# Attention of layer 0: pairs of heads for latent and for context tokens in turn, instead of all latent pairs first

## The chip, the core and the metric

One core of one Trainium2 chip runs the whole two-layer network in one launch. The metric is the device time of that launch in microseconds (us); lower is better. The engines are named as the profile does: PE is TensorE (matrix multiply; PEld its weight loads), DVE is VectorE, ACT is ScalarE, POOL is GpSimd, SP is SyncE, which here issues the weight transfers.

## The reference

Two layers work on 256 latent tokens and 256 context tokens. Each has three token mixers (a short convolution, neighbourhood attention with 6 heads, window attention with 6 query heads over 2 key heads), a gated merge, and a mixture of experts. What matters here is the attention. A latent query sees latent and context keys in one softmax, a context query only context keys, and layer 1 needs no context output:

```python
def token_mixers(h, hc, w_in, conv_w, rpb, sink, w_branch, w_o, row, col, need_ctx):
    ...
    y_b = neighbourhood_attn(heads(nq, H_NA), heads(nk, H_NA), heads(nv, H_NA), cnk, cnv, rpb)
    y_c = window_attn(axial_rope(heads(wq, H_Q), row, col), axial_rope(heads(wk, H_KV), row, col),
                      heads(wv, H_KV), cwk, cwv, sink)
    ...
    yc_b = ctx_attn(heads(cnq, H_NA), cnk, cnv, None)
    yc_c = ctx_attn(heads(cwq, H_Q), cwk, cwv, sink)
```

Each is softmax(scale * q k^T + bias or mask, and a sink logit in the window family) times v, with a head dimension of 64.

## The kernel before

The kernel is written by hand for each engine: every engine runs its own instruction stream in the order in which the code emits it, and semaphores tie the streams together. No scheduler reorders anything.

The attention of a layer is a software pipeline over the list `STEPS[l]`. A step is one head for 256 queries, either of the latent tokens (score matrix 256 x 512: latent keys, then context keys) or of the context tokens (256 x 256). Steps come in pairs that share score banks, the output bank and the PV matmuls. Layer 0 has 24 steps: 12 latent, then 12 context; layer 1 has the 12 latent ones only. In both, the neighbourhood heads ("na") come first, then the window heads ("win"). For step s the work is:

- PE, line 1006: scores. Part 0 is against latent keys (latent steps only), part 1 against context keys; 4 matmuls for each part and step, 8 for a pair.
- DVE, line 1885: scale and bias or mask of part 0 into `S` (latent only). ACT, line 1492: copy and scale of part 1 into `S` (both kinds). Line 1889 writes the sink (win only).
- DVE, line 1916: the row maximum (`negmax`), over 512 columns for latent rows, 256 for context rows, in two query blocks.
- ACT, line 1474: the exponential with its sum, two instructions and two reads of the accumulator.
- DVE, lines 1907 and 1909: reciprocal of the sum, then two multiplications, after which the step's probabilities are ready.
- PE, line 1021: transposes, 8 for a latent step, 4 for a context step. DVE line 1901 and ACT line 1483 each copy half of the result to `PT`.
- PE, line 1036: the product with v, once a pair, 16 matmuls (latent) or 8 (context); ACT line 1500 copies it out.

PE also works off one chunk of the modulation matrix (line 865, 16 matmuls) in each pair of layer 0, and two in most pairs of layer 1; after every fourth chunk DVE adds its bias (lines 1692 and 1696). The weights of these chunks and of the gates behind the attention stream through a ring of 6 slots of 1 MB, filled by SP in a fixed order.

In the loop of PE over s the order is written out by hand. With s odd, step s + 1 opens the next pair, s - 1 is the first step of the current pair, and s - 3 opens the pair before it:

```python
                    if s % 2:
                        if s + 2 < n:
                            scores(l, s + 1, 0)
                        if 0 <= s - 3 < n:
                            attend(l, s - 3)
                    if 0 <= s - 1 < n:
                        turn_p(l, s - 1)
                    if s % 2 and s + 2 < n:
                        scores(l, s + 1, 1)
                    if 0 <= s - 1 < n:
                        for i in mod_chunks(l, s - 1):
                            mod(*MOD_IN[l][i // 4], i % 4)
```

In its loop over s, DVE does in this order: part 0 of s (and the sink), a modulation bias where due, the copy of s - 2, the multiplication of s - 1, the maximum of s. ACT does: the exponential of s - 1, the copy of s - 2, part 1 of s, and at even s the output copy of the pair that began with s - 4.

Of the kernel before, what the change touches and what calls it, by code (L numbers as in the profile page):

```python
# [21 lines left out]
SEQ, CTX, DEPTH = 256, 256, 2  # L22
# [215 lines left out]
def steps(l):  # L238

    heads = [("na", h) for h in range(H_NA)] + [("win", g * 3 + h) for h in range(H_Q // H_KV) for g in range(H_KV)]  # L240
    return [(family, h, on_ctx) for on_ctx in ((False, True) if l < DEPTH - 1 else (False,)) for family, h in heads]


STEPS = [steps(l) for l in range(DEPTH)]
STEP0 = [0, len(STEPS[0])]
QT = [4, 2]
# [2083 lines left out]
```

How the kernel before makes its waits and increments, by code:

```python
        def landed(eng, key, i=None):  # L518
            j = AT[key]
            eng.wait_ge(loaded[j % SLOTS], lin(i, LOADED[j], 16 * 3 * UNROLL // SLOTS))
# [89 lines left out]
        @block.sync  # L610
# [12 lines left out]
            def load(j, i=None, e=None):  # L623
                kind, l, c = STREAM[j]
                dst = chunk(STREAM[j])
                if j >= SLOTS:
                    sp.wait_ge(*released(STREAM[j - SLOTS], i))
                done = loaded[j % SLOTS]
                if kind == "mod":
                    sec, j2 = divmod(c, 4)
# [39 lines left out]
            for tt in range(4):  # L671
                rows = t["x" if tt < 2 else "ctx"][0]
                sp.dma_start(X[:, tt, :], rows[tt % 2 * P:(tt % 2 + 1) * P, :]).then_inc(x_in[tt], 16)
            j = 0
            for l in range(DEPTH):
                if l:
                    for tt in range(QT[0]):
                        sp.wait_ge(got_in[tt], 32)
                first = AT[("eg", l, 6)]
                while j < first:
                    load(j)
# [11 lines left out]
                last = AT[("ed", l, NE - 1)]  # L696
                while j <= last:
                    load(j)
                    j += 1
                sp.wait_ge(meta_ready, l + 1)
                n_spill = sp.value_load(meta[0:1, 0:1], min_val=0, max_val=SPILL[l])
                with sp.If(n_spill > 0):
# [15 lines left out]
            def link(ins):  # L719
                seq[0] += 1
                ins.then_inc(pool_seq, 1)
                pool.wait_ge(pool_seq, seq[0])
# [546 lines left out]
            def spill(l):  # L1269
                pe.wait_ge(meta_ready, l + 1)
```

## Time and profile before

| what | value |
|---|---|
| time, median of 3 runs | 1422.01 us (1418.68 to 1424.83) |
| the profiled execution | 1418.55 us, of which the span on the core is 1416.9 us |
| PE busy over the span | 1210.5 us, 85% |
| DVE / ACT / POOL busy | 648.4 / 436.8 / 137.9 us |
| latent part of layer 0's attention | 157.9 to 212.05 us: PE busy 45.10, DVE 43.83, ACT 34.90 us; granted clock 0.94 |
| context part of it | 212.05 to 248.8 us: PE busy 27.24, DVE 23.92, ACT 24.57 us; granted clock 1.00 |

The two parts of the attention take 54.15 and 36.75 us; they are bounded by the first score matmul, the first product with v that nothing of the latent scores precedes any more, and the first matmul of the gates. The granted clock is that of PE as a share of full speed, averaged over a stretch; busy times are those inside a stretch, and a matmul's end is modelled.

### The profile page before, as it was taken

To read this page: it belongs to the slowest core of one execution; us is meant where nothing else is said; L and a number is where in the kernel's file an instruction comes from. 1 tells how busy PE (TensorE), PEld (TensorE's weight loads), DVE (VectorE), ACT (ScalarE), POOL (GpSimd) and SP (SyncE) were. 2 spreads that over 40 slices of the span, in tenths; PEclk is the share of its full clock that TensorE was granted. 3 is DMA by queue.
4 is the path that set the end of the run, shared out by engine and by line. 5 is a ranking of instruction groups with operands and counts; after the bars stand their busy time and mean duration, and the time that the engine had idled before them with its cause. 6 is when DMAs were issued, how large, how long until landed. Compare 5 with 4: busy or idle time off the path is not lost.

```text
span 1416.9 us, 22231 instructions
## 1 busy us (share of the span) xinstructions
PE 1210.5 (85%) x8870; PEld 916.4 (65%) x8870; DVE 648.4 (46%) x1461; ACT 436.8 (31%) x1025; POOL 137.9 (10%) x175
## 2 busy tenths in 40 slices
PE   4999887999998979899888379998998688887872
PEld 2788754888888756556565169956998554554540
DVE  1545686354445583222221285586777543232223
ACT  2533466433343430001000274266666300000001
POOL 1510000111103401000000201000111100000001
PEclk9899999999999989999999769999999899999996
DMA  9952245322323679999999674257554479999994
GB/s 349 322 171 70 82 149 180 118 89 90 113 96 120 217 263 370 371 417 411 413 405 417 231 222 149 99 173 241 183 185 154 170 312 419 421 423 423 422 423 168
DMA packets 128927, 356.03 MB, mean 251 GB/s; under 512 B 20456, under 2 KB 82144, under 8 KB 104256
## 3 DMA queue, kind: packets, MB, share of 16 engines
q1 hardware_dynamic: 116560, 317.68, 60.2%
q0 software_dynamic: 6528, 18.59, 4.2%
q10 hardware_dynamic: 5744, 18.43, 3.3%
q8 instruction: 66, 1.08, 0.3%
q14 instruction: 29, 0.24, 0.1%
HBM read 332.62 MB, written 22.06 MB: 250 GB/s over the span
## 4 chain that ended last, share of the span: by engine, by line
PE 71%; DMA 11%; DVE 9%; issue 4%; ACT 2%; another core or an unknown queue 1%; SPq 0%; POOL 0%; DVEq 0%; POOLq 0%; ACTq 0%
PE banks L925 32%; PE banks L1154 13%; PE banks L1168 7%; PE banks L1146 5%; DMA ring<-in_w_e_up 4%; PE banks L1093 4%; DMA ring<-in_w_e_down 4%; PE banks L865 2%; PE banks L1021 2%; DMA ring<-in_w_mod 2%; PE banks L1036 2%; PE banks L1006 2%; PE banks L1118 1%; DVE att L1901 1%
## 5 line engine op out<-in xcount | busy, mean ns | idle before, releaser
L1815 DVE TENSOR_TENSOR w_lo<-ring,w_hi 128x256 fp32r<-128x256 f32 x480 | 222.7, 474 | 238.8 <-ACT w_hi L1447 237.7
L1447 ACT ACTIVATE w_hi<-ring 128x256 fp32r<-128x256 f32 x480 | 197.4, 416 | 301.4 <-PE banks L925 252.4
L1154 PE MATMUL banks<-ring,arena 128*64 128x256 f32 x2048 | 236.8, 386 | 45.5 <-issue 19.8
L1154 PEld LDWEIGHTS banks<-ring,arena 128*64 128x64 f32 x2048 | 158.9, 139 | 114.4 <-issue 40.1
L925 PE MATMUL banks<-h_hi,w_hi 128*128 128x512 f32 (+1 forms) x640 | 221.7, 346 | 5.8 <-DVE h_lo L1746 4.4
L925 PE MATMUL banks<-h_lo,w_hi 128*128 128x512 f32 (+1 forms) x640 | 220.2, 344 | 0.0
L925 PE MATMUL banks<-h_hi,w_lo 128*128 128x512 f32 (+1 forms) x640 | 220.0, 344 | 0.0
L1168 PE MATMUL banks<-ring,att 128*64 128x512 f32 x512 | 120.3, 612 | 25.9 <-issue 15.1
L925 PEld LDWEIGHTS banks<-h_hi,w_hi 128*128 128x128 f32 x640 | 122.8, 192 | 22.3 <-ACT arena L1418 4.7
L925 PEld LDWEIGHTS banks<-h_hi,w_lo 128*128 128x128 f32 x640 | 122.8, 192 | 14.0
L925 PEld LDWEIGHTS banks<-h_lo,w_hi 128*128 128x128 f32 x640 | 122.9, 192 | 13.7
L1569 ACT ACTIVATE arena<-banks 128x256 f32<-128x256 f32 x32 | 12.3, 383 | 325.7 <-PE banks L1154 325.7
L2149 DVE TENSOR_TENSOR arena<-arena,banks 128x256 f32<-128x256 f32 x32 | 13.5, 422 | 208.6 <-PE banks L1154 208.6
L925 PE MATMUL banks<-w_hi,h_hi 128*128 128x256 f32 x320 | 93.5, 292 | 9.4 <-DVE w_lo L1815 9.2
L1168 PEld LDWEIGHTS banks<-ring,att 128*64 128x64 f32 x512 | 38.0, 139 | 89.6 <-issue 77.7
L925 PE MATMUL banks<-w_hi,h_lo 128*128 128x256 f32 x320 | 91.7, 287 | 0.0
L925 PE MATMUL banks<-w_lo,h_hi 128*128 128x256 f32 x320 | 91.6, 286 | 0.0
L1146 PE MATMUL banks<-att_r,h_hi 128*128 128x256 f32 x336 | 85.4, 293 | 0.0
L1146 PE MATMUL banks<-att_r,h_lo 128*128 128x256 f32 x336 | 81.2, 280 | 0.0
L1146 PEld LDWEIGHTS banks<-att_r,h_hi 128*128 128x128 f32 x336 | 63.4, 189 | 16.7 <-issue 16.7
L925 PEld LDWEIGHTS banks<-w_hi,h_hi 128*128 128x128 f32 x320 | 62.5, 195 | 12.3 <-DVE w_lo L1815 11.1
L865 PE MATMUL banks<-ring,cond 128*32 128x256 f32 x768 | 53.5, 412 | 18.5 <-DMA ring<-in_w_mod 18.0
(228 smaller groups left out, 1562.2 us busy)
## 6 DMA issues: line engine op xcount, KB each, us to landing
ring<-in_w_e_gate SPq DMA_DIRECT2D x64, 1024.0 KB, 9.5
ring<-in_w_e_up SPq DMA_DIRECT2D x64, 1024.0 KB, 9.6
ring<-in_w_e_down SPq DMA_DIRECT2D x64, 1024.0 KB, 10.1
ring<-in_w_mod SPq DMA_DIRECT2D x48, 1024.0 KB, 5.2
ring<-in_w_in SPq DMA_DIRECT2D x38, 1024.0 KB, 5.5
expert_rows<-arena ACTq DMA_DIRECT2D x32, 512.0 KB, 8.4
ring<-in_w_o SPq DMA_DIRECT2D x8, 1024.0 KB, 5.1
ring<-in_w_branch SPq DMA_DIRECT2D x8, 640.0 KB, 4.9
```

The source lines that it names most:

```text
L865: ins = mm(banks[32 * q:32 * q + 32, mod_bank(l, sec), 0:CW], cond32[:, 2 * j2 + k, :], w[:, k, q * CW:(q + 1) * CW], start=j2 == 0 and k ...
L925: ins = mm(out_ap, a, b, start=k == 0 and p_ == 0, stop=k == KD - 1 and p_ == 2)
L1006: ins = mm(banks[:, 2 * e + part, b * SEQ:(b + 1) * SEQ], arena[p0:p0 + HD, tn, q0 + b * P:q0 + (b + 1) * P], arena[p0:p0 + HD, kt, part * ...
L1021: ins = turn(banks[:, 4 + b, q * P:(q + 1) * P], S[s % 3][:, b, q * P:(q + 1) * P], ident)
L1036: ins = mm(banks[HD * e:HD * e + HD, O_BANK, 0:2 * P], vals[:, t0 + q, v0:v0 + HD], PT[e][:, q, :], start=q == 0, stop=q == n - 1)
L1093: ins = mm(outs[half], wt, y, start=k == BRANCH[b][0] and p_ == 0, stop=k == BRANCH[b][-1] and p_ == 2)
L1118: ins = mm(banks[0:NR, 0, 0:n], w_router[:, k, :], hT[k][:, 0:n], start=k == 0, stop=k == KD - 1)
L1146: ins = mm(out, h[:, tt, k * P:(k + 1) * P], picked[:, tt, :], start=tt == 0 and h is th_hi, stop=tt == QT[l] - 1 and h is th_lo)
L1154: ins = mm(banks[e * CAP:(e + 1) * CAP, bank, 0:DE], x[:, k, e * CAP:(e + 1) * CAP], w[:, k * DE:(k + 1) * DE], start=k == 0, stop=k == KD ...
L1168: ins = mm(banks[e * CAP:(e + 1) * CAP, Y_BANK + half, :], rows[:, k, e * CAP:(e + 1) * CAP], w[:, k * D + half * 512:k * D + half * 512 + ...
L1447: fn(w_hi[:, u % AHEAD, :, :], chunk(key)[:, q * KU:(q + 1) * KU, :], ACT.Copy).then_inc(w_hi_ready, 1)
L1815: v.tensor_tensor(w_lo[:, u % AHEAD, :, :], chunk(key)[:, q * KU:(q + 1) * KU, :], w_hi[:, u % AHEAD, :, :].bitcast(F32), ALU.subtract).th ...
```

## The change

`steps(l)` lists, for each pair of heads, the pair for latent tokens and right behind it the same pair for context tokens. Everything else of the program is as it was: the same instructions, the same buffers, the same waits (they count steps and latent steps in the new order). Layer 1 has no context steps, so its list is as before. All lines behind the function move down by 2.

```diff
 def steps(l):
 
     heads = [("na", h) for h in range(H_NA)] + [("win", g * 3 + h) for h in range(H_Q // H_KV) for g in range(H_KV)]
-    return [(family, h, on_ctx) for on_ctx in ((False, True) if l < DEPTH - 1 else (False,)) for family, h in heads]
+    pairs = [heads[n:n + 2] for n in range(0, len(heads), 2)]
+    streams = (False, True) if l < DEPTH - 1 else (False,)
+    return [(family, h, on_ctx) for pair in pairs for on_ctx in streams for family, h in pair]
```

On PE, in the middle of the latent part before, one pair's turn of the loop reads as follows. L1021 are transposes, L865 the modulation chunk, L1006 scores (the first are those against latent keys, the second those against context keys), L1036 the product with v.

```order
L1021 MATMUL banks<-consts,att 128x128 x8
L865 MATMUL banks<-ring,cond 32x256 x8
L1006 MATMUL banks<-arena 128x256 x4
L1036 MATMUL banks<-att,arena 64x256 x8
L1021 MATMUL banks<-consts,att 128x128 x8
L1006 MATMUL banks<-arena 128x256 x4
```

The order counts the instructions of a merged row in its own way; its x4 of scores are the 8 matmuls of a pair in the profile, its x8 of L1036 the 16. In the changed kernel (lines 2 higher) two turns of the loop, around the third and fourth pairs, read:

```order
L1038 MATMUL banks<-att,arena 64x256 x4
L1023 MATMUL banks<-consts,att 128x128 x8
L1008 MATMUL banks<-arena 128x256 x4
L1023 MATMUL banks<-consts,att 128x128 x8
L867 MATMUL banks<-ring,cond 32x256 x8
L1008 MATMUL banks<-arena 128x256 x4
L1038 MATMUL banks<-att,arena 64x256 x8
L1023 MATMUL banks<-consts,att 128x128 x4
L1008 MATMUL banks<-arena 128x256 x4
L1023 MATMUL banks<-consts,att 128x128 x4
L867 MATMUL banks<-ring,cond 32x256 x8
```

The long product with v (x8, of the latent pair) and the latent-key scores that stand just ahead of it now stand between the long transposes of the latent pair and the short ones (x4) of the context pair; the short product (x4) stands ahead of the long transposes.

On DVE, before, each latent step has one turn of this form (L1885 part 0, L1901 copy of the transposed step s - 2, L1909 multiplication of s - 1, L1916 maximum of s):

```order
L1885 SCALAR_TENSOR_TENSOR att<-banks,strip 128x256 x2
L1901 COPY att<-banks 128x4x128
L1907 RECIPROCAL rsum<-esum 128x2
L1909 TENSOR_SCALAR att<-att,rsum 128x512 x2
L1916 TENSOR_REDUCE negmax<-att 128x2
```

In the changed kernel the second step of a latent pair and the first of the context pair behind it read:

```order
L1887 SCALAR_TENSOR_TENSOR att<-banks,strip 128x256 x2
L1903 COPY att<-banks 128x2x128
L1909 RECIPROCAL rsum<-esum 128x2
L1911 TENSOR_SCALAR att<-att,rsum 128x512 x2
L1918 TENSOR_REDUCE negmax<-att 128x2
L1903 COPY att<-banks 128x4x128
```

A latent step's part 0 and multiplication now share a turn with the short copy of a context step, and the long copy of a latent step (128x4x128) opens the turn of a context step, which has no part 0.

## Rows read from the trace of the kernel before

**Rows 1.** Timeline, one turn of latent pairs: start us, us, engine, line, what

```profile
184.61 0.88 DVE L1909 TENSOR_SCALAR att<-att,rsum 128x512 f32<-128x512 f32 x2
...
185.55 1.09 PE L1021 MATMUL banks<-consts,att 128*128 128x128 f32 x8 [0.76 <-DVE att L1909]
...
186.70 0.72 ACT L1474 ACTIVATE att<-att,negmax 128x513 f32<-128x513 f32 x1 [1.02 <-DVE negmax L1916]
...
188.13 0.57 ACT L1483 ACTIVATE att<-banks 128x512 f32<-128x512 f32 x1
...
188.46 0.88 DVE L1909 TENSOR_SCALAR att<-att,rsum 128x512 f32<-128x512 f32 x2
...
188.80 1.95 PE L1036 MATMUL banks<-att,arena 128*64 128x256 f32 x16
189.25 1.22 DVE L1916 TENSOR_REDUCE negmax<-att 128x2 f32<-128x1026 f32 x1
...
190.50 0.72 ACT L1474 ACTIVATE att<-att,negmax 128x513 f32<-128x513 f32 x1 [1.32 <-DVE negmax L1916]
190.68 1.09 PE L1021 MATMUL banks<-consts,att 128*128 128x128 f32 x8
...
191.70 1.13 PE L1006 MATMUL banks<-arena 64*128 64x256 f32 x8
...
192.87 0.60 ACT L1492 ACTIVATE att<-banks 128x512 f32<-128x512 f32 x1 [0.36 <-PE banks L1006]
...
193.50 1.22 DVE L1916 TENSOR_REDUCE negmax<-att 128x2 f32<-128x1026 f32 x1
...
194.75 0.73 ACT L1474 ACTIVATE att<-att,negmax 128x513 f32<-128x513 f32 x1 [1.02 <-DVE negmax L1916]
```

**Rows 2.** Timeline, one turn of context pairs

```profile
234.38 0.51 ACT L1474 ACTIVATE att<-att,negmax 128x257 f32<-128x257 f32 x1 [0.48 <-DVE negmax L1916]
...
235.39 0.36 ACT L1483 ACTIVATE att<-banks 128x256 f32<-128x256 f32 x1
...
235.85 1.08 PE L1036 MATMUL banks<-att,arena 128*64 128x256 f32 x8 [0.78 <-issue]
...
236.86 0.66 PE L1021 MATMUL banks<-consts,att 128*128 128x128 f32 x4
...
237.45 1.13 PE L1006 MATMUL banks<-arena 64*128 64x256 f32 x8
...
238.61 0.60 ACT L1492 ACTIVATE att<-banks 128x512 f32<-128x512 f32 x1 [0.27 <-PE banks L1006]
...
239.24 0.69 DVE L1916 TENSOR_REDUCE negmax<-att 128x2 f32<-128x514 f32 x1 [0.31 <-ACT att L1492]
...
239.96 0.51 ACT L1474 ACTIVATE att<-att,negmax 128x257 f32<-128x257 f32 x1 [0.48 <-DVE negmax L1916]
```

**Rows 3.** Timeline of PE in layer 1, transposes to product with v

```profile
948.88 1.09 PE L1021 MATMUL banks<-consts,att 128*128 128x128 f32 x8
...
950.90 1.13 PE L1006 MATMUL banks<-arena 64*128 64x256 f32 x8
951.96 1.95 PE L1036 MATMUL banks<-att,arena 128*64 128x256 f32 x16
```

**Rows 4.** Timeline, the start of layer 0's attention: PE's third score group, ACT's fifth exponential

```profile
162.66 2.08 PE L1006 MATMUL banks<-arena 64*128 64x256 f32 x8 [2.72 <-DVE att L1885]
...
178.65 0.72 ACT L1474 ACTIVATE att<-att,negmax 128x512 f32<-128x512 f32 x1 [1.01 <-DVE negmax L1916]
```

**Rows 5.** Busy times by stretch: PE, PEld, DVE, ACT, POOL, clock, DMA, GB/s

```profile
164.00:166.00 2.00, 2.00 (x10) 1.35 (x8) 2.00 (x5) 0.29 (x1) 0.00 (x0) 0.50 0.00 0
```

**Rows 6.** Timeline, PE's last transposes of layer 0's attention

```profile
244.56 0.66 PE L1021 MATMUL banks<-consts,att 128*128 128x128 f32 x4 [1.47 <-DVE att L1909]
```

**Rows 7.** Timeline of PE in the experts of layer 1, two gaps of like length

```profile
1171.30 5.35 PE L1168 MATMUL banks<-ring,att 128*64 128x512 f32 x16 [2.02 <-issue]
...
1203.58 3.65 PE L1168 MATMUL banks<-ring,att 128*64 128x512 f32 x16 [1.95 <-DMA ring<-in_w_e_down]
```

## The prediction

> **What bounds the kernel now.** I read the busy shares first (PE 85%), then the timeline of all engines between 158 and 249 us, the one place that the change touches. There no engine is full: PE works 45 of 54 us in the latent part and 27 of 37 in the context part. So the stretch is a loop of waits, and I looked for the loop by following each instruction back to what it waited for.
>
> For a latent pair it runs thus, start to start [rows 1]: the exponential of the pair's first step at 186.70; ACT's next instruction, the copy of the last transposes, at 188.13 (1.43); the product with v of the pair before at 188.80 (0.67); transposes 190.68 (1.88); context-key scores 191.70 (1.02); their copy by ACT 192.87 (1.17); maximum 193.50 (0.63); next exponential 194.75 (1.25). Sum 8.05 us, the pair's period. The context pairs run round the same loop [rows 2]: 1.01 + 0.46 + 1.01 + 0.59 + 1.16 + 0.63 + 0.72 = 5.58 us. Call it loop A. In layer 1 two modulation chunks are worked off in such a pair and PE stands almost gapless [rows 3], so PE's own sum cannot be far below 8.05 there; in layer 0 it has slack in either part.
>
> A second path couples the same instructions, call it path B: exponential, multiplication, maximum, exponential, step after step, without PE. For a latent step: from 186.70 to the multiplication 188.46 is 1.76, to the maximum 189.25 0.79, to the second exponential 190.50 1.25, together 3.80 [rows 1]. Two such steps are 7.60, less than 8.05, so path B hides behind loop A among latent pairs.
>
> **What the change removes, adds and moves.** Nothing is added or removed: each instruction, transfer and wait stays, the sum of loop A over a latent and a context pair stays 8.05 + 5.58 = 13.63 us, since each of its terms comes once in either order. SP's loads keep their order; a chunk is worked off each pair as before. What moves is which terms stand between the same two meeting points. I split the period at the exponential of each pair's first step.
>
> *Half 1, from the latent pair's first exponential to the context pair's.* Loop A now carries a short product (context pair before) and a short maximum: 1.43 + 0.46 + 1.01 + 1.02 + 1.17 + 0.63 + 0.72 = 6.44. Path B still has two latent steps: 3.80, then 1.76 + 0.79 + 0.72 (a context maximum ends it [rows 2]) = 3.27, together 7.07. So path B sets this half, 7.07 instead of 6.44.
>
> *Half 2, back to the next latent exponential.* Loop A alone would give 1.01 + 0.67 + 1.88 + 0.59 + 1.16 + 0.63 + 1.25 = 7.19; the product would start at 7.07 + 1.68 = 8.75 from the latent exponential. But PE must first finish what is queued: the second latent transposes wait for path B. Their multiplication starts at 3.80 + 1.76 = 5.56, the transposes 0.94 later (184.61 to 185.55 [rows 1]), at 6.50. Behind them stand the chunk, the latent-key scores of the next pair and only then the product; in layer 1, where nothing interrupts that chain, transposes to product take 951.96 - 948.88 = 3.08 [rows 3]. The product starts at 9.58, 0.83 later than loop A allows. Then 1.88 + 0.59 + 1.16 + 0.63 + 1.25 = 5.51 to the next latent exponential, at 15.09.
>
> So a latent and a context pair take 15.09 instead of 13.63 us, **+1.46**. I checked the other waits against this layout: the multiplication of the first context step must wait for DVE's copy of the second latent step, whose transposes begin at 6.50, and is done about 9.1, ahead of its transposes at 11.46; buffers and banks are free earlier in each case. The modulation biases (0.42 us each, 3 of them) fall into DVE's waits for the exponential, as does the sink. The waits that grow: PE idles some 1.4 us ahead of the second latent transposes and some 1.9 us ahead of the short product, and DVE waits for transposes.
>
> *The start.* There PE idles 2.72 us waiting for DVE and then runs eight score matmuls in 2.08 instead of 1.13 us [rows 1, 4]; the granted clock is 0.50, the 1.2 GHz level, in the stretch from 164 to 166 [rows 5]. After the change this score group is not there (the second pair is a context pair), so PE idles until the first transposes, and I let it run at the low level about as long. The fifth exponential (first of the second latent pair) waits for transposes, chunk and latent-key scores as above and comes at about 178.0, against 178.65 before [rows 4]; 177.3 if the clock is back at once.
>
> *The end.* The sixth latent pair's exponential comes four periods later, at 178.0 + 60.4 + about 0.2 for a bias add (the second has two instructions) = 238.6. Behind it no further latent scores stand ahead of the product, which starts at 8.75; transposes at 10.63; the last ones wait for copy and multiplication, some 2.0 behind, at 12.6. That is 251.2, where they stood at 244.56 before [rows 6]: **+6.6 us**. The chunk, last product and gates follow as they did. Nothing behind absorbs it: the gates' weights depend on ring slots freed by chunks, which move with the stretch; layer 1 and the experts do not change.
>
> Sum against the profiled execution: 1418.55 + 6.6 = 1425.2. Its time lies 3.5 us under the median of the runs, so against the median 1422.0 + 6.6 = **1428.6 us**. The unknown parts: the gap between scores and product (1.06, or up to 1.2 if a wait is checked late) is worth up to +0.6 over four periods, the start -0.7 to +0.7: own range 1427 to 1430.
>
> **Rivals.** *PE's clock falls at the new gaps.* The new 1.9 us gap comes in each period, with one of 1.4 us 3 us behind it. For it: after a 2.02 us gap sixteen matmuls took 5.35 us, after one of 1.95 us 3.65 [rows 7], so the new gap lies at the edge, and a 2.72 us one did bring the low level [rows 4, 5]. Each fall costs about the 1.70 that those rows differ by, as the short product, long transposes and scores stand on loop A. With one to five falls: +1.7 to +8.5 on top, 1430 to 1437; likeliest five or so if they occur at all, 1437. This would follow the Trainium skill, page "TensorE: Matmul & The Clock Gate", section "HAM oscillation — how this bites in real kernels": a wait between bursts of matmuls can drop the clock, so that each burst starts cold, every time round. By that rule the sum would be 1437; the rows of this case show both outcomes at this length.
>
> *No coupling.* If path B is shorter than its rows say, because DVE's waits in them are not needed, loop A holds throughout and the time is 13.63 a period: 1422, within 0.5 us. It decides if the second latent transposes start by 8.75 - 3.08 = 5.67 instead of 6.50. Against: 3.80 + 1.76 + 0.94 are back-to-back dependent instructions.
>
> *Faster: PE's wait fills up.* If the order allowed context work into the latent part's waits, so that only PE's instructions counted, their start-to-start sum for both pairs is 1.01 + 1.02 + 1.14 + 2.02 (long transposes and chunk) + 1.06 + 1.88 + 0.59 + 1.16 + 1.6 (short ones and chunk) = 11.5 us, 2.1 less a period, and about -10 us in all: 1412. It would decide once the exponential of a step came ready before PE needed it. Against: all streams keep their fixed depth, and loop A's sum of 13.63 has every term in either order. I leave it a small chance, above all for the unforeseen.
>
> **How the numbers follow.** Forecast (paths cross, clock stays) 0.55; clock falls 0.20; no coupling 0.17; faster 0.08. A measurement of this kernel tells about 0.5%, 7.1 us, from no change. The forecast of +6.6 lies just inside, so its own runs of luck put 0.25 above and 0.30 inside; the clock rival is all above (one fall or more), no coupling is inside. Slower 0.46, same 0.46, faster 0.08. The range leaves out the faster rival and the worst of the clock: 1421 to 1438.
>
> **What would show it.** Starts of first exponentials of latent pairs 15.1 us apart (13.6 by no coupling), context ones about 7.1 behind each; PE idle 1.4 us ahead of the second latent transposes; scores directly followed by the long product with no wait; PE's 1.9 us gap ahead of the short product, and granted clock 1.00 behind it. The attention ends near 255.4 in place of 248.8. I am wrong if the long product still waits for ACT's copy (path B shorter), if score matmuls behind a gap take 2 us (clock), or if the gates or a later stage begin with a different wait for a transfer.

## The result and the profile after

The changed kernel takes 1429.82 us (median of 7 runs, 1427.35 to 1433.06), the kernel before 1423.01 us (7 runs, 1418.68 to 1425.30). The ratio given with the runs, which is not that of the two medians, is 1.0065, with a 95% interval of 1.004 to 1.009: 9.2 us, or 5.7 to 12.8. The medians lie 6.8 us apart. The kernel is slower either way, and the interval holds the forecast +6.6. The forecast time was 1428.6 us, on a median before of 1422.01 us from three runs; over seven runs it is 1.0 us higher.

The head of the profile after, busy us by engine, shows the same number of instructions on each of the five engines (one record more in all) and the same busy times on DVE, ACT and POOL to within 1.2 us. PE's is 7.6 us longer, but only 0.8 of it lie in the attention (73.18 us busy from 159.33 to 257.35, against 72.34 before); the rest comes from stages that the change does not touch:

```profile
span 1425.9 us, 22232 instructions
...
PE 1218.1 (85%) x8870; PEld 920.0 (65%) x8870; DVE 648.7 (45%) x1461; ACT 437.4 (31%) x1025; POOL 139.1 (10%) x175
```

The span grew by 9.0 us between the two profiled executions. The attention of layer 0 begins at 159.33 instead of 157.94 us (1.4 us of it lie ahead of anything changed), lasts 93.76 instead of 86.62 us from the first score matmul to the last transposes (+7.1), and what follows takes 1172.8 instead of 1172.3 us.

One full period in the timeline of the changed kernel, start us, us, engine, line (2 above those of before), what; it answers to [rows 1, 2]:

```profile
194.96 0.72 ACT L1476 ACTIVATE att<-att,negmax 128x512 f32<-128x512 f32 x1 [1.01 <-DVE negmax L1918]
...
196.72 0.88 DVE L1911 TENSOR_SCALAR att<-att,rsum 128x512 f32<-128x512 f32 x2
...
196.85 1.08 PE L1038 MATMUL banks<-att,arena 128*64 128x256 f32 x8 [1.96 <-DVE att L1903]
197.52 1.21 DVE L1918 TENSOR_REDUCE negmax<-att 128x2 f32<-128x1024 f32 x1
...
198.76 0.72 ACT L1476 ACTIVATE att<-att,negmax 128x512 f32<-128x512 f32 x1 [1.52 <-DVE negmax L1918]
...
200.52 0.88 DVE L1911 TENSOR_SCALAR att<-att,rsum 128x512 f32<-128x512 f32 x2
...
201.32 0.68 DVE L1918 TENSOR_REDUCE negmax<-att 128x2 f32<-128x512 f32 x1
...
201.46 1.10 PE L1023 MATMUL banks<-consts,att 128*128 128x128 f32 x8 [1.44 <-DVE att L1911]
202.03 0.51 ACT L1476 ACTIVATE att<-att,negmax 128x256 f32<-128x256 f32 x1 [0.51 <-DVE negmax L1918]
...
202.49 1.07 PE L867 MATMUL banks<-ring,cond 128*32 128x256 f32 x16
...
203.03 0.58 ACT L1485 ACTIVATE att<-banks 128x512 f32<-128x512 f32 x1
...
203.49 1.13 PE L1008 MATMUL banks<-arena 64*128 64x256 f32 x8
...
204.55 1.95 PE L1038 MATMUL banks<-att,arena 128*64 128x256 f32 x16
...
206.43 0.66 PE L1023 MATMUL banks<-consts,att 128*128 128x128 f32 x4
207.01 1.13 PE L1008 MATMUL banks<-arena 64*128 64x256 f32 x8
...
208.18 0.60 ACT L1494 ACTIVATE att<-banks 128x512 f32<-128x512 f32 x1 [0.67 <-PE banks L1008]
...
208.81 1.22 DVE L1918 TENSOR_REDUCE negmax<-att 128x2 f32<-128x1026 f32 x1 [0.49 <-ACT att L1494]
...
210.07 0.72 ACT L1476 ACTIVATE att<-att,negmax 128x513 f32<-128x513 f32 x1 [1.02 <-DVE negmax L1918]
```

Read it by the two paths. Half 1 runs from 194.96 to 202.03, 7.07 us, and its steps are those of path B: multiplication at +1.76, maximum at +2.56, second exponential at +3.80, multiplication at +5.56, the short maximum at +6.36, context exponential at +7.07. PE meanwhile waits 1.96 us ahead of the short product and 1.44 us ahead of the second long transposes. Half 2 runs to 210.07, 8.04 us: ACT has begun the copy that the long product needs at 203.03, and could have released it about 0.67 later, at 203.70; but the product starts at 204.55, right behind the scores, with no wait of its own. PE's queue was late, by 0.85 us. The period is 15.11 us.

The low clock appeared once inside the loop. The busy times of two stretches of the changed kernel (us, PE, PEld, DVE, ACT, POOL, granted clock, DMA share, GB/s):

```profile
182.00:184.00 2.00, 2.00 (x11) 1.44 (x8) 1.10 (x1) 0.86 (x3) 0.00 (x0) 0.50 0.85 346
...
196.00:211.00 15.00, 11.52 (x104) 7.08 (x104) 10.84 (x27) 9.33 (x27) 2.60 (x4) 1.00 0.60 210
```

0.50 is the 1.2 GHz level, 1.00 the 2.4 GHz level. In front of the first stretch PE had idled 1.97 us; the short product and the transposes behind the gap run at the low level:

```profile
181.22 1.41 PE L1038 MATMUL banks<-att,arena 128*64 128x256 f32 x8 [1.97 <-DVE att L1903]
182.56 1.97 PE L1023 MATMUL banks<-consts,att 128*128 128x128 f32 x8
...
184.63 0.69 DVE L1903 COPY att<-banks 128x512 f32<-128x512 f32 x1 [1.53 <-PE banks L1023]
```

### The profile page after: what moved, and what is told of

Its sections match the earlier page's. It is cut to its first block, busy times and chain, and to the rows that moved or that the text cites. A ratio compares the mean times of both kernels' runs of the same rounds, so it can differ in the third digit from the quotient of the medians.

```text
span 1425.9 us, 22232 instructions
## 1 busy us (share of the span) xinstructions
PE 1218.1 (85%) x8870; PEld 920.0 (65%) x8870; DVE 648.7 (45%) x1461; ACT 437.4 (31%) x1025; POOL 139.1 (10%) x175
## 4 chain that ended last, share of the span: by engine, by line
PE 71%; DMA 12%; DVE 9%; issue 4%; ACT 2%; another core or an unknown queue 1%; SPq 0%; POOL 0%; DVEq 0%; POOLq 0%; ACTq 0%
PE banks L927 32%; PE banks L1156 12%; PE banks L1170 7%; DMA ring<-in_w_e_up 5%; DMA ring<-in_w_e_down 5%; PE banks L1148 4%; PE banks L1095 4%; PE banks L1023 2%; PE banks L1038 2%; PE banks L867 2%; PE banks L1008 2%; DMA ring<-in_w_in 1%; DMA ring<-in_w_mod 1%; PE banks L1120 1%; DVE att L1911 1%
## 5 line engine op out<-in xcount | busy, mean ns | idle before, releaser
L927 PEld LDWEIGHTS banks<-w_hi,h_hi 128*128 128x128 f32 x320 | 63.6, 199 | 12.6 <-DVE w_lo L1817 11.4
```

What stands on the lines that cost most here:

```text
L927: ins = mm(out_ap, a, b, start=k == 0 and p_ == 0, stop=k == KD - 1 and p_ == 2)
```

## The experiments

Ten runs followed, of nine further kernels and of the changed one again. For each I read the starts of the first exponential of every pair; the difference from a latent pair to the context pair behind it is half 1, back to a latent pair half 2. Among like pairs there is one period. Stage is the time from the first score matmul of layer 0's attention to its last transposes, rest what the span holds behind these.

| kernel | ratio to before (95%) | stage, us | rest, us | halves or periods, us |
|---|---|---|---|---|
| before | 1 | 86.62 | 1172.3 | latent 8.05, context 5.57 |
| changed | 1.0065 (1.004 to 1.009) | 93.76 | 1172.8 | 7.07 + 8.04; once 8.02 + 7.60 |
| changed, again | 1.0065 (1.0041 to 1.0088) | 94.58 | 1172.5 | 7.06 + 8.03; 8.02 + 7.76, 8.02 + 7.91, 8.14 + 7.27 |
| blocks of two pairs | 1.0021 (0.9998 to 1.0044) | 86.55 | 1176.5 | 7.60, 7.51, 6.66, 6.16 |
| changed, chunk moved | 1.0048 (1.0030 to 1.0065) | 91.29 | 1178.7 | 7.05 + 7.19; twice half 1 of 8.06 to 8.08 |
| changed, short maximum | 1.0008 (0.9987 to 1.0030) | 87.87 | 1175.4 | 6.53 + 7.50 |
| before, chunk moved | 1.0013 (0.9995 to 1.0031) | 84.92 | 1171.3 | 8.05, 5.57 |
| before, short maximum | 0.9999 (0.9984 to 1.0014) | 85.56 | 1172.0 | 7.83 to 7.89 (8.11 with a bias add), 5.58 |
| before, chunk moved, copy first in context pairs | 1.0024 (1.0003 to 1.0046) | 86.52 | 1177.2 | 8.05, 5.61 |
| before, both edits | 1.0005 (0.9982 to 1.0028) | 83.21 | 1172.7 | 7.52, 5.58 |
| changed, both edits | 1.0017 (0.9998 to 1.0035) | 83.93 | 1170.9 | 6.53 + 6.65 |
| changed, gaps filled | 1.0092 (1.0062 to 1.0122) | 93.30 | 1173.9 | 7.06 + 8.03 (half 1 of 7.37 with a bias add) |

The rest, among the kernels that leave it alone, lies between 1171.3 and 1178.7 us in single profiled executions, 7.4 us apart. The four kernels with the short maximum do touch it, since that edit also applies to the 12 latent maxima of layer 1. So the ratios can tell some 0.3% apart, and the stage column and the halves carry the finer verdicts.

**The changed kernel again.** No edit.

> The changed kernel once more, for a second profile. Crossing of paths (my theory): the first exponentials of latent pairs stand 15.1 us apart in the periods without a clock change (15.11 measured in the first profile between 194.96 and 210.07), and 15.4 in the one with the two-instruction bias. Clock rival: the low level behind a 1.97 us gap, which cost 0.5 us in the second period of the first profile, would come again, at this or another place, and more often than once if it made the loss. Time: 6 to 8 us above the kernel before.

The ratio repeats to the fourth digit. Undisturbed periods read 7.06 + 8.03 = 15.09. The low level came three times in this execution, behind two gaps of 1.97 and 1.92 us and behind one of 2.04 (from the transposes on), and stayed away behind others of 1.97 and 1.92. Half 1 then reads 8.02 instead of 7.06 (8.14 instead of 7.38 where the bias add is), and half 2 gives back 0.1 to 0.8 of it. Its end hangs on the start of the second long transposes, and that shifts less: by 0.68, 0.83 and 0.01 us here, which are the three losses of a period, and by 0.52 in the first execution, where DVE's copy of the slow transposes, at 184.63 above, held up the multiplication behind it. So the clock rival is real, but three falls cost 1.5 us in this execution and one cost 0.5 in the first. It comes on top of the loss and does not make it.

**Blocks of two pairs.** Latent, latent, context, context, three times over.

```diff
-    pairs = [heads[n:n + 2] for n in range(0, len(heads), 2)]
+    pairs = [heads[n:n + 4] for n in range(0, len(heads), 4)]
```

> Blocks of two latent pairs and the same two context pairs (three blocks) instead of one and one. Crossing of paths: two pairs of a kind in a row let loop A and path B run level again. Half by half: second latent pair after 7.60 us (path B; loop A alone gives 6.97), first context pair after 7.52, second after 6.66, next latent pair after 6.11, together 27.9 for two latent and two context pairs, against 27.3 in long runs and 30.2 in the alternation. So +1 to +2 us over the kernel before, 5 us under the changed one. Rival, a fixed price for each switch between latent and context: 5 switches instead of 11, against 1 before, would give 40% of the loss, +2.8 us. Rival, clock at gaps of 1.9 us: no such gap here, so 0.

The first exponential of each pair of the second block and of the third block's first pair, from ACT's timeline of this kernel:

```profile
190.23 0.72 ACT L1476 ACTIVATE att<-att,negmax 128x512 f32<-128x512 f32 x1 [1.01 <-DVE negmax L1918]
...
197.83 0.73 ACT L1476 ACTIVATE att<-att,negmax 128x513 f32<-128x513 f32 x1 [1.04 <-DVE negmax L1918]
...
205.34 0.51 ACT L1476 ACTIVATE att<-att,negmax 128x256 f32<-128x256 f32 x1 [0.48 <-DVE negmax L1918]
...
212.00 0.51 ACT L1476 ACTIVATE att<-att,negmax 128x257 f32<-128x257 f32 x1 [0.48 <-DVE negmax L1918]
...
218.16 0.72 ACT L1476 ACTIVATE att<-att,negmax 128x513 f32<-128x513 f32 x1 [1.01 <-DVE negmax L1918]
```

The differences are 7.60, 7.51, 6.66 and 6.16, where 7.60, 7.52, 6.66 and 6.11 were expected. Loop A alone would give 6.97 for the first of them; the other three are its own sums. From the third pair's exponential to the last transposes the stage takes 67.42 us against 65.91 before: +1.5, about what 0.67 us a block asks for. The start was 1.6 us shorter, since the clock was back sooner there, so the stage as a whole came out even. A fixed price for a switch does not fit: nearly the whole loss, 0.63 of 0.67 us, lies between two latent pairs, where nothing is switched and path B is the longer one, and the two switches of a block cost 0.05 us at most. The ratio, 1.0021, cannot tell the two apart.

**The changed order, chunk moved.** PE works off the modulation chunk where it idles.

```diff
-                    if 0 <= s - 1 < n:
-                        for i in mod_chunks(l, s - 1):
+                    at = s - l
+                    if 0 <= at < n:
+                        for i in mod_chunks(l, at):
                             mod(*MOD_IN[l][i // 4], i % 4)
```

> The changed order with one move: in layer 0 PE works off the modulation chunk of a pair right behind the context-key scores, where it idles 1.43 us waiting for the multiplication, instead of between the second transposes and the long product. Crossing of paths: half 1 stays 7.07 us; in half 2 the queue of PE ahead of the long product shrinks from 3.08 to 2.08 us, so the product starts at 8.75 (ACT's copy) instead of 9.58; period 14.26 instead of 15.09. Over the four full periods -3.3 us against the changed kernel, so about +3.5 over the kernel before. No coupling: no change at all. Clock rival: the gap ahead of the short product grows from 1.9 to 2.1 us, the low level comes more often and the time rises, +2 us or more over the changed kernel.

PE's timeline in this kernel, one period without a fall of the clock:

```profile
194.54 1.08 PE L1038 MATMUL banks<-att,arena 128*64 128x256 f32 x8 [2.21 <-DVE att L1904]
...
196.58 1.14 PE L1008 MATMUL banks<-arena 64*128 64x256 f32 x8
197.64 1.07 PE L867 MATMUL banks<-ring,cond 128*32 128x256 f32 x16
199.14 1.09 PE L1023 MATMUL banks<-consts,att 128*128 128x128 f32 x8 [0.43 <-DVE att L1912]
200.16 1.13 PE L1008 MATMUL banks<-arena 64*128 64x256 f32 x8
201.39 1.95 PE L1038 MATMUL banks<-att,arena 128*64 128x256 f32 x16
...
208.79 1.08 PE L1038 MATMUL banks<-att,arena 128*64 128x256 f32 x8 [2.21 <-DVE att L1904]
```

PE's wait ahead of the second transposes fell from 1.44 to 0.43, and these start where they did, 4.60 us behind the short product's start; the long product stands 2.25 behind them instead of 3.09. Half 2 is 7.19 us, exactly loop A's, and 194.54 to 208.79 is 14.25. That shows the second part of the mechanism, PE's queue. The two falls of the clock in this profile, behind gaps of 2.21, took back 1.0 us each, with nothing returned in half 2, which is loop A's here. So the gain over the changed kernel is 1.9 us from the third pair to the end (71.84 against 73.75) instead of the expected 3.3, and 0.0017 in the ratio, whose intervals overlap: the finding rests on the periods.

**The changed order, short maximum.**

```diff
-                        v.tensor_reduce(negmax[:, s % 3, :], buf[:, :, 0:w], AX.X, ALU.max, negate=True)\
+                        k1 = w if on_ctx else 256
+                        v.tensor_reduce(negmax[:, s % 3, :], buf[:, :, w - k1:w], AX.X, ALU.max, negate=True)\
                             .then_inc(max_ready, 1)
```

> The changed order with a shorter maximum in latent steps: over the last 256 score columns (context keys, and the sink) instead of all 512, so the computation is changed in that the exponential is shifted by another number. That takes some 0.53 us from each of the 12 latent maxima. Crossing of paths: both maxima of a latent pair are on the path (one in half 1, one in half 2), so -1.06 us a period, 14.03 instead of 15.09, and about -5 to -6 us in all against the changed kernel. If only loop A counted, one maximum a pair would be on the path: -0.53 a period, -3 us in all.

The first exponentials of a latent pair, the context pair behind it and the next latent pair, from ACT's timeline of this kernel:

```profile
192.96 0.72 ACT L1476 ACTIVATE att<-att,negmax 128x512 f32<-128x512 f32 x1 [0.48 <-DVE negmax L1919]
...
199.49 0.51 ACT L1476 ACTIVATE att<-att,negmax 128x256 f32<-128x256 f32 x1 [0.51 <-DVE negmax L1919]
...
206.99 0.72 ACT L1476 ACTIVATE att<-att,negmax 128x513 f32<-128x513 f32 x1 [0.48 <-DVE negmax L1919]
```

The halves are 6.53 (6.54 between other pairs) and 7.50, where 6.54 and 7.49 follow from taking 0.53 out of each. Both maxima of a latent pair are on the path, one in either half. The stage fell by 5.9 us, of which some 0.5 are the fall of the clock that did not come (PE's gap is 1.38 to 1.50 us here) and 0.5 a shorter start; the ratio went from 1.0065 to 1.0008. The edit also reaches layer 1: its 12 latent maxima become shorter too, which the expectation left out. That gains nothing there. From the fourth score group of layer 1 to its last the kernels take 28.95 to 29.1 us with either maximum.

**The same two edits in the order of before.**

> The order of before with the chunk moved behind the context-key scores in layer 0. Among latent pairs the chunk takes 1.0 us where PE idles 0.76, so the second transposes come 0.25 us later, but the queue ahead of the product shrinks by 1.0 and the product waits for ACT's copy as before: period 8.05. Context pairs: gap 0.4, product waits for the copy: period 5.58. So no change, within 1 us. If PE's queue were what bounds the latent part already, it would gain up to 0.2 us a pair.

No change in the periods (8.05 and 5.57). The stage is 1.7 us shorter; 0.65 of it lie in the loop and its end, the rest in the start (19.67 instead of 20.71 us to the third pair's exponential), where the clock comes back at another moment. The queue of PE did not bound the old order.

> The order of before with the shorter maximum in latent steps (over the last 256 score columns instead of 512; the exponential is shifted by another number). Among latent pairs loop A falls from 8.05 to 7.52, path B from 7.60 to 6.54, but a third loop through PE and the copy of DVE (second transposes, chunk, latent-key scores, product, first transposes, DVE's copy, multiplication, second transposes: 3.08 + 1.88 + 1.18 + 0.61 + 0.19 + 0.94 = 7.88 us) has no maximum in it and takes over: 7.88, -0.17 a pair, about -1 us in all. If the busy time of DVE were what counts, -0.53 for each of 12 steps, -6 us, as much as in the changed order.

In this stage the busy time of DVE fell by 6.4 us (6.5 in the changed order), and the stage by 1.1. One latent period of PE in this kernel shows what took over: it waits for the multiplication only, and the product stands right behind the scores.

```profile
183.60 1.09 PE L1021 MATMUL banks<-consts,att 128*128 128x128 f32 x8
...
186.52 1.09 PE L1021 MATMUL banks<-consts,att 128*128 128x128 f32 x8 [0.77 <-DVE att L1909]
187.54 1.07 PE L865 MATMUL banks<-ring,cond 128*32 128x256 f32 x16
188.54 1.13 PE L1006 MATMUL banks<-arena 64*128 64x256 f32 x8
189.61 1.95 PE L1036 MATMUL banks<-att,arena 128*64 128x256 f32 x16
191.49 1.09 PE L1021 MATMUL banks<-consts,att 128*128 128x128 f32 x8
```

183.60 to 191.49 is 7.89, the third loop, written down as 7.88. The same edit is worth 5.9 us in one order and 1.1 in the other, or 1.06 us against 0.2 per latent pair inside the loops: a strong sign that different paths bound them.

**Both edits together, in either order.** The two diffs above.

> The order of before with both edits: the shorter maximum in latent steps (last 256 score columns only, another shift of the exponential) and the chunk behind the context-key scores. The shorter maximum alone brought the latent period to 7.83 to 7.89 us only, as I expected of the third loop through PE's queue (7.88). With the chunk out of that queue it is 6.86 long, so loop A should set the period: 7.52 us. If it stays at 7.85, the third loop was not the cause. Context pairs 5.58. In all -2.5 to -3.5 us against the kernel before, at the edge of what the ratio can tell.

> The changed order with both edits. Crossing of paths: half 1 6.54 us (path B, still 0.1 above loop A's 6.44), half 2 loop A alone: 7.19 - 0.53 = 6.66 (PE's queue ends before ACT's copy); period 13.20, against 13.10 (7.52 + 5.58) for the same two edits in the order of before. So the two orders should come out equal within 1 us, apart from clock falls at the 2 us gaps, 1 us each. A fixed price of switching between latent and context would leave this kernel 6 us over the other one.

Before, both: 7.52, loop A, as between these two latent pairs, so the third loop did run through PE's queue:

```profile
193.19 0.72 ACT L1475 ACTIVATE att<-att,negmax 128x513 f32<-128x513 f32 x1 [0.48 <-DVE negmax L1918]
...
200.71 0.73 ACT L1475 ACTIVATE att<-att,negmax 128x513 f32<-128x513 f32 x1 [0.48 <-DVE negmax L1918]
```

Changed, both: 6.53 + 6.65 = 13.18 against 7.52 + 5.58 = 13.10. PE in the latter kernel, one period:

```profile
185.28 1.95 PE L1038 MATMUL banks<-att,arena 128*64 128x256 f32 x16
...
192.15 1.08 PE L1038 MATMUL banks<-att,arena 128*64 128x256 f32 x8 [1.68 <-DVE att L1904]
...
198.46 1.95 PE L1038 MATMUL banks<-att,arena 128*64 128x256 f32 x16
```

With path B and the queue shortened, alternation costs 0.08 us a period instead of 1.46, and the stages differ by 0.7 us (83.93 and 83.21) instead of 7.1. That settles the cause: once these two paths are short, nothing else in the alternation costs more than 0.08 us a period. Here the gaps of PE are 1.68 to 1.80 us, and the clock did not fall. Both kernels have the shortest stages of all, some 3 us under the kernel before, but the ratios (1.0005 and 1.0017) do not show them faster, and the maximum they use is not the row's.

**Gaps filled.** Behind the chunk of each context pair, with the wait that the next product has anyway:

```diff
+                    if l == 0 and s % 4 == 0 and 0 < s < n:
+                        pe.wait_ge(o_ready, (s - 2) // 2)
+                        for _ in range(8):
+                            turn(banks[:, O_BANK, SEQ:SEQ + P], ident, ident)
```

> The changed kernel with 8 more transposes of the identity into an unused part of a PSUM bank in each of the five 1.9 us gaps of PE ahead of a short product (they take 1.0 us there and are waited for by nobody). Clock rival: PE stays busy, the low level no longer comes inside the loop, and the halves all read 7.07 and 8.02, -0.5 to -1.5 us against the changed kernel. If the clock falls all the same, it is not these gaps that bring it. Crossing of paths: beyond that nothing changes, the kernel stays some 6 us over the one before.

PE's timeline, the added transposes (L1063) and the rest of the gap:

```profile
195.23 1.09 PE L1063 MATMUL banks<-consts 128*128 128x128 f32 x8
197.26 1.08 PE L1038 MATMUL banks<-att,arena 128*64 128x256 f32 x8 [0.94 <-DVE att L1907]
...
201.86 1.09 PE L1023 MATMUL banks<-consts,att 128*128 128x128 f32 x8 [1.43 <-DVE att L1915]
```

With 0.94 us left of the gap the low level did not come inside the loop, and the halves read 7.06 and 8.03 (7.37 where the bias add is). The stage, 93.30, is 0.5 us under the changed kernel's and 6.7 over that of before: this is the loss without the clock. The expected gain of 0.5 to 1.5 us over the changed kernel does not show in the ratio. That is 1.0092, higher than the stage explains; its interval overlaps that of the changed kernel, and what else might be in it stays open.

**Copy first in context pairs.** On the order of before, with the chunk moved, ACT's copy at odd s stands ahead of the exponential if s - 2 is a context step:

```diff
+                    first = s % 2 == 1 and 0 <= s - 2 < n and STEPS[l][s - 2][2]
+                    if 0 <= s - 1 < n and not first:
+                        exponential()
...
                         fn(PT[s % 2][:, 0:k, P:2 * P], banks[:, 5, 0:k * P].rearrange("p (k q) -> p k q", k=k), ACT.Copy)\
                             .then_inc(pt_act, 1)
+                    if 0 <= s - 1 < n and first:
+                        exponential()
```

> A candidate for a version faster than both, on the order of before: the chunk moved as in the run beside it, and in the context pairs ACT copies the transposes of the step before (the pair's second) ahead of the exponential instead of behind it. In context pairs the copy, 0.36 us, fits into ACT's 0.48 us wait for the maximum, the product no longer waits for the exponential, and loop A (5.58) opens; path B, twice 2.60, sets the period: about 5.2. Six periods, -2 us, too little for a ratio to tell; the starts of exponentials in the profile show it. If context pairs stay at 5.58, the copy was not what the product waited for.

A miss. ACT, DVE and PE in this kernel:

```profile
234.10 0.69 DVE L1923 TENSOR_REDUCE negmax<-att 128x2 f32<-128x514 f32 x1
234.31 0.66 PE L1021 MATMUL banks<-consts,att 128*128 128x128 f32 x4
...
235.00 0.39 ACT L1488 ACTIVATE att<-banks 128x256 f32<-128x256 f32 x1 [0.65 <-PE banks L1021]
235.05 0.42 DVE L1908 COPY att<-banks 128x256 f32<-128x256 f32 x1 [0.19 <-DVE att L1896]
235.28 0.50 ACT L1475 ACTIVATE att<-att,negmax 128x257 f32<-128x257 f32 x1
235.53 1.08 PE L1036 MATMUL banks<-att,arena 128*64 128x256 f32 x8 [0.57 <-DVE att L1908]
```

The maximum is done at 234.79, but the exponential starts at 235.28: ACT first waits for the transposes (234.31 to 234.97) and copies. The wait that the product was rid of now stands in front of the exponential, and the period is 5.61. I had counted the copy as 0.36 us inside an idle wait and left out when its data come.

## Why the prediction was right, and where not

*The bound before.* Loop A for both kinds of pair and path B hidden behind it: the blocks experiment and the short maximum in the old order gave their periods to 0.05 us. Right.

*Half 1.* 7.07 forecast; of the five after the start three read 7.07, one 7.38 with the two-instruction bias in it, one 8.02 with the fall of the clock. *Half 2.* 8.02 forecast, 8.02 to 8.04 measured, with the long product behind the scores as described, and 7.60 once, behind the fall of the clock. Period 15.09 forecast, 15.11 and 15.09 measured; +1.46 a period is shown by three edits that remove one or both parts of it.

*The start.* -0.65 forecast; from the first score matmul to the third pair's exponential 20.01 us against 20.71, so -0.70. The idle time there was 4.75 instead of 2.72 us and the low level came as assumed. The agreement to 0.05 us is luck: the start took 19.67, 20.66 and 20.71 us in three kernels in the order of before with full maxima, and 19.86 in the changed kernel's second profile. *The end.* The last transposes 12.6 behind the sixth latent exponential: 12.52.

*The sum.* 93.3 us forecast for the stage (251.2 - 157.94), 93.76 measured; the 0.5 us between them is about the one fall of the clock. Over the whole kernel the forecast was +6.6. The medians give +6.8, those of the second set of runs +8.4 (1428.56 against 1420.17), and the ratio 1.0065 gives +9.2. What the runs bear out is the mechanism and the size of some 7 us in the stage; that 6.6 and 6.8 lie so close is luck.

*What was off.* The step that missed is the price of the clock. That rival was priced wrongly and stood as an alternative where it is an addition. I charged 1.70 us for each fall, as if the short product, transposes and scores stood on the path. In half 1 they do not: path B is 0.63 longer than loop A, so PE's 1.6 us of slowness cost 0.95 (8.02 against 7.07), and half 2 returned part.

One to three falls in an execution cost 0.5 to 1.5 us, not 1.7 to 8.5. The Trainium skill's page "TensorE: Matmul & The Clock Gate", section "HAM oscillation — how this bites in real kernels", describes a kernel whose clock falls in every turn of its loop, behind waits for DMA that are longer than the gaps here. In this case it fell at 4 of the 10 gaps of 1.92 to 2.04 us in two executions of the changed kernel. So the traces agree that waits between bursts can bring the low level, but at these lengths it does not come every time round.

The faster rival and "no coupling" fell with the undisturbed period of the trace: the second long transposes start 6.50 us behind the latent exponential, as forecast, and not by 5.67.

## What to carry to other kernels

When a loop is a ring of waits, such as loop A or path B, rather than a full engine, mixing long and short steps keeps each ring's sum but not the maximum over the rings: split the period at the points where the rings meet, and take the longer one for each part. If two rings take turns, the loss is the sum of both overhangs, here 0.63 + 0.83 = 1.46 us. Shortening an instruction that lies on both (here the maximum) paid some five times in the mixed order what it paid in the unmixed one.

An edit that fills an idle wait has to be checked for when its own input comes, and not only for whether it fits.

## What the runs showed of the hardware

The clock fell behind gaps of 1.92 and 1.97 us in some periods and not behind others of the same length in the same execution. It did not fall behind those of 0.90 to 1.02 (gaps filled), 1.38 to 1.50 (short maximum) or 1.68 to 1.80 us (both edits), nor behind one of 2.00 us in each of two kernels in the order of before (chunk moved, with and without copy first). It fell twice of five behind gaps of 2.21 to 2.34 (changed order, chunk moved). So at these lengths the length of PE's wait alone did not decide it.

The start of the attention, with gaps of 2.2 to 4.8 us and the low level behind them, took between 18.9 and 20.7 us to the third pair in the kernels run here. How long the low level lasted differs from profile to profile and is part of that; the short maximum takes off part of it too. Single profiled executions also differed by 7.4 us in stages that no edit touched, so a change of 3 us, as in the two kernels with both edits, is seen in the stage and not in the ratio.
